# Expert loop: arms of the up projection in another order, and the last pass in the loop

## The edit

The three arms of the up projection stand in the order 192, 160, 128 rows instead of 128, 160, 192, so that the 128-row arm is the one directly in front of the down projection. The separate copy of the pass behind the loop is gone: the loop runs all 32 passes, and the transposes for the next pass stand under a branch that is not taken in pass 31. The matmuls that are executed, their order and their semaphores are the same.

```diff
                 for d in range(DN_CH):
                     if d == 1 and ahead:
-                        turn_x(p + 1, True)
+                        with pe.If(p < E_N - 1):
+                            turn_x(p + 1, True)
                     pe.wait_ge(lo_done, p * 4 + d + 1)
...
                 n = pe.value_load(over_row[0:1, bass.ds(p * 4 + 3, 1) if not isinstance(p, int) else slice(4 * p + 3, 4 * p + 4)], min_val=0, max_val=SEQ)
-                with pe.If(n < P + 1):
-                    up(p, P)
+                with pe.If(n > P + 32):
+                    up(p, PASS)
                 with pe.If(n > P):
                     with pe.If(n < P + 33):
                         up(p, P + 32)
-                with pe.If(n > P + 32):
-                    up(p, PASS)
+                with pe.If(n < P + 1):
+                    up(p, P)
                 down(p, n, ahead)
 
             turn_x(0)
-            with pe.Fori(0, E_N - 1) as p:
+            with pe.Fori(0, E_N) as p:
                 pe_pass(p, True)
-            pe_pass(E_N - 1, False)
```

## What the kernel has to compute

```python
def moe_ffn(h, router_w, router_b, w_up, b_up, w_down, b_down):
    logits = (h @ router_w + router_b).astype(jnp.float32)
    top_vals, top_idx = lax.top_k(logits, TOP_K)          # TOP_K = 4 of 32
    gates = jax.nn.softmax(top_vals, axis=-1)
    ...                                                   # rows grouped by expert
    def expert_block(args):
        tok, e = args
        xb = h[tok]
        up = xb @ w_up[e] + b_up[e]                       # 1024 -> 2048
        act = clamped_swiglu(up[:, :D_FF], up[:, D_FF:])
        return act @ w_down[e] + b_down[e]                # 1024 -> 1024
    ...                                                   # weighted, summed by token
```

## Where the time went without the edit

| what | value |
|---|---|
| median of three runs | 2887.48 us (2868.58 to 2911.60) |
| the profiled execution, its time | 2878.74 us |
| its span in the trace | 2876.8 us |
| TensorE matmul, busy | 2693.4 us (94% of the span) |
| VectorE, busy | 1355.5 us (47%) |
| ScalarE, busy | 879.1 us (31%) |
| share of TensorE in the chain that ended last | 92% |
| the 32 expert passes | from about 1290 us to 2839 us |

### One profiled run, no edit

How to read it: one execution, slowest core, us unless ns; L and a number is a source line. 1 busy time by engine, 2 the same in 40 slices (tenths; PEclk the granted TensorE clock), 3 DMA queues, 4 the chain that set the end, 5 groups by cost and what they waited for, 6 DMA issues and landing times.

```text
span 2876.8 us, 43871 instructions
## 1 busy us (share of the span) xinstructions
PE 2693.4 (94%) x16083; PEld 2314.4 (80%) x16084; DVE 1355.5 (47%) x2698; ACT 879.1 (31%) x1345; POOL 468.0 (16%) x519
## 2 busy tenths in 40 slices
PE   6998869999999999989999999999998999998994
PEld 4665547777778887959999999999998999997993
DVE  3133313333356663444665466564645565664444
ACT  2101022322345551312342333332323233432223
POOL 1455410000000000231111111211111111111100
PEclk9999979989989999969999999999999999999997
DMA  5301110000001113067898898997887889987853
GB/s 149 89 23 30 30 37 1 15 15 2 12 30 45 44 59 118 30 250 246 281 346 285 267 336 306 312 339 233 289 273 248 306 301 309 353 300 237 266 175 126
DMA packets 246057, 511.48 MB, mean 178 GB/s; under 512 B 31505, under 2 KB 63761, under 8 KB 245970
## 3 DMA queue, kind: packets, MB, share of 16 engines
q1 hardware_dynamic: 203664, 445.23, 43.7%
q0 software_dynamic: 22400, 51.29, 7.2%
q10 hardware_dynamic: 19906, 13.72, 1.8%
HBM read 475.92 MB, written 42.63 MB: 180 GB/s over the span
## 4 chain that ended last, share of the span: by engine, by line
PE 92%; DVE 3%; issue 2%; ACT 1%; DMA 1%; ACTq 1%; SPq 0%; DVEq 0%; POOL 0%; POOLq 0%
PE bank L1306 35%; PE bank L1940 5%; PE bank L1336 4%; PE bank L1337 4%; PE bank L1338 4%; PE bank L1221 4%; PE bank L1845 4%; PE bank L1988 3%; PE bank L1990 3%; PE bank L1989 3%; PE bank L1929 3%; PE bank L1809 3%; PE bank L1863 2%; PE bank L1962 2%; PE bank L1328 2%
## 5 line engine op out<-in xcount | busy, mean ns | idle before, releaser
L1306 PEld LDWEIGHTS bank<-arena,ring 128*128 128x128 f32 x4096 | 514.3, 192 | 14.3 <-issue 12.0
L1306 PE MATMUL bank<-arena,ring 128*128 128x128 f32 (+2 forms) x4096 | 516.1, 288 | 10.3 <-issue 10.3
L1306 PE MATMUL bank<-arena 128*128 128x128 f32 (+2 forms) x4096 | 512.8, 287 | 0.0
L1306 PEld LDWEIGHTS bank<-arena 128*128 128x128 f32 x4096 | 509.7, 191 | 0.0
L1118 DVE TENSOR_SCALAR arena<-bank,arena 128x192 f32<-128x192 f32 x512 | 189.4, 411 | 360.5 <-PE bank L1306 359.5
L1104 DVE TENSOR_TENSOR lo_arena<-arena,w_hi 128x2048 fp32r<-128x2048 f32 x128 | 292.0, 2281 | 0.0
L945 ACT ACTIVATE w_hi<-arena 128x2048 fp32r<-128x2048 f32 x128 | 242.6, 1895 | 0.0
L1336 PE MATMUL bank<-w_hi,act_hl 128*128 128x512 f32 x512 | 205.4, 401 | 22.2 <-issue 22.2
L1337 PE MATMUL bank<-w_hi,act_hl 128*128 128x512 f32 x512 | 202.3, 395 | 0.0
L1338 PE MATMUL bank<-lo_arena,act_hl 128*128 128x512 f32 x512 | 200.9, 392 | 0.0
L955 ACT ACTIVATE act_hl<-arena 128x384 fp32r<-128x384 f32 x128 | 67.0, 524 | 417.1 <-DVE arena L1133 417.1
(11 more groups left out here) (338 smaller groups left out, 4076.0 us busy)
## 6 DMA issues: line engine op xcount, KB each, us to landing
ring<-in_w_up_dram SPq DMA_DIRECT2D x128, 1024.0 KB, 7.3
arena<-in_w_up_dram SPq DMA_DIRECT2D x128, 1024.0 KB, 6.7
arena<-in_w_down_dram SPq DMA_DIRECT2D x128, 1024.0 KB, 5.9
ring<-in_w_in_dram SPq DMA_DIRECT2D x15, 1024.0 KB, 5.5
arena<-in_x_dram SPq DMA_DIRECT2D x16, 512.0 KB, 8.9
ring<-in_w_ssm_glu_dram SPq DMA_DIRECT2D x8, 512.0 KB, 4.4
ring<-in_w_attn_o_dram SPq DMA_DIRECT2D x4, 1024.0 KB, 5.2
ring<-in_w_out_dram SPq DMA_DIRECT2D x4, 1024.0 KB, 5.2
```

The source lines that it names most:

```text
L1306: ins = pe.matmul(bank[u % 4][:, a * PASS:a * PASS + rows], up_chunk(2 * m + k // 4)[:, k % 4, f:f + P], x_T[:, k, 0:rows], start=(k == 0) ...
```

## Measured

Slower: a run takes 5.6% more time than it did.

| | before | after |
|---|---|---|
| median of four executions | 2878.76 us (2868.58 to 2911.60) | 3046.74 us (3040.16 to 3047.84) |
| ratio, 95% interval | | 1.0558 (1.0467 to 1.0649) |
| span of the profiled execution | 2876.8 us | 3046.0 us |
| instruction fetches of 16 KB | 65 | 159 |
| stops in the expert passes put down to "issue" | 35.0 us | 166.1 us |

The account below looks back on a forecast made before the run. The prediction took TensorE to bound the expert stage, with only its idle gaps open to change. It summed 22.2 + 2.7 - 11 = 14 us less, 2887 - 14 = about 2873 us, range 2845 to 2902 us in 8 of 10 cases.

Parts of the forecast that it names:

- TensorE sets the pace: In the expert stage TensorE's up projection runs back to back, 28.58 us for a 128-row pass; only its idle moments can change.
- 18 narrow passes: Passes counted as taking the 128-row arm, 2304 / 128 = 18; before the change they jump over two arms ahead of down.
- the two stops of 11.1 us before: Ahead of down in two narrow passes, read as late instructions behind the jump; 22.2 us together should go.
- the term for what comes back ahead of up: Narrow passes now jump over two arms ahead of up; half of the large stops return there, 11 us.
- the entry of the separate copy: Gap ahead of up on entering the separate copy of pass 31; 2.72 us, should go.
- The way to the other side: Fetch doesn't follow the two-arm jump at the loop's top: 35 to 85 us lost; slower by over 2%, chance 0.07.

## Afterwards

### Why the prediction was wrong

The prediction said 2873 us (2845 to 2902), 14 us less than before; the measured time is 3046.74 us against 2878.76 us.

**The main cause.** TensorE's loop body is 1796 instructions, 112 KB (1796 counted in the built program, 64 bytes each by the estimate from the fetches), and a body of this size is kept from turn to turn only where it happens to lie right. The change added two instructions to the body, rearranged it and took away the copy behind it, and now the body is fetched again after each of the 13 passes with more than 128 rows that has a successor (159 instruction fetches of 16 KB against 65). TensorE stands still for 3 to 14.6 us each time: 166.1 us of stops in the expert passes against 35.0 us. Of the 169 us by which the traced execution grew, these stops are 131 us, longer matmul times at a lower granted clock (0.94 against 0.99 over the expert passes) 30 us, and waits for VectorE 9 us. With the body cut to 1275 instructions, by leaving one of three arms out, the changed kernel had no such stop and took 2918.56 us although its matmuls are wider; 124 matmul and weight-load instructions that never run, ahead of the loop, then changed it by 1.6 us. The same addition made the full-size changed kernel 296 us slower (3342.80 against 3046.74 us), and 14 such instructions made the kernel before 439 us slower (3312.69 against 2873.95 us). That the body is fetched again is read from the traces; that its size is the reason rests on the smaller body alone, at two places.

**Right:** that TensorE sets the pace and that the executed matmuls don't change. The group that it counted as 18 narrow passes is there, and so are the 12 of 160 rows.

**Right in kind:** the two stops of 11.1 us before were read as instructions that come late. Around each stood nine fetches of 16 KB, as around the stops after the change.

**Wrong, the step that failed:** the term for what comes back ahead of up. The prediction counted "half of the large stops as coming back there, 11 us", the length of one stop. 13 stops between passes came, 154 us. The two large stops ahead of down did go, as forecast, but the reasoning behind both terms, "the narrow arm runs straight into down, so the two stops of 22.2 us should go", took the jump in front of down for the cause of the stops. The jump is only where a loss that happened earlier is paid. What matters is whether the body is still there at the turn of the loop. If it is, jumps cost nothing visible in either order (16 of 18 narrow passes before the change, all passes with two arms). If it isn't, there is one wait for the top and one for each arm jumped over: 3.0 us with no arm, 8.1 to 9.9 us with one, 14.2 to 14.6 us with two. The stops before the change were a sign that the body had no room to spare, and the question to ask was its size in bytes, which no term of the sum contained.

The Trainium skill bears on this in "Runtime: NRT & Kernel Launch", section "Instruction fetch mechanics": it gives TensorE's instruction memory as 128 KiB, 2048 instructions, refilled in blocks of 256, with the next block fetched ahead. The traces agree with the blocks (14 packets of 16 KB over 3540 matmuls and weight loads) and are in keeping with the size: 1275 instructions stay at either of two places, and 1794 stayed for sixteen passes at one place, while with the loop moved on by 19 instructions TensorE stopped at 29 of 30 turns. The same section says in other sentences that the memory is only two lines, and that a taken branch to a place outside the current window of two pages has to wait for a fetch. For TensorE the trace of the kernel before differs: with no fetch from 1345 to 2120 us, its narrow passes jumped over two arms, some 1040 instructions or four blocks, and the loop went back over seven.

**Left out:** the clock, 30 us, and the waits for VectorE behind the stops, 9 us.

**Wrong, the entry of the separate copy (2.7 us less):** pass 31, now in the loop, came after a wide pass and waited 8.05 us.

**The way to the other side** was named in the right place, a fetch that doesn't follow the jump at the top of the loop, and was given 2920 to 2970 us. It was too small by half at its upper end (85 us of loss against 168 us): it took one late fetch, 1.9 to 4.8 us, in each narrow pass. A miss at the top costs 14.2 to 14.6 us for a narrow pass, and in the changed kernel it comes behind wide passes only (ahead of 8 narrow passes and 5 wide ones).

**Which part of the change does it.** The falling order alone cost 2.5% (2935.91 us), the loop with its branch alone 14.7% (3305.69 us), both together 5.6%. The parts don't add. My reading, which no run shows, is that the body, or the arms within it, lie differently in the blocks of 16 KB each time and are run through in different orders. Not settled is why the body is lost only behind wide passes and kept behind narrow ones, after the change (13 times), with the falling order alone (4) and before (2); whether the branch's two instructions or the missing copy behind the loop does the harm; and which instruction triggers the fetch that pushes the body out. A picture of mine in which the end of the body lay too close to a block's end forecast a gain from moving it by 129 instructions; the kernel got slower by 296 us.

### What to carry to other kernels

Count the bytes of a hardware loop's body before another arm, copy or branch goes into it (here 64 per instruction; a written matmul of up became four instructions, one of down two). Then look at the instruction queue's packets in the profile. In this kernel no packets during the loop meant that the body stayed, and two stops with nine packets each were the sign of a body at the edge, where small edits cost 2.5 to 16%. Dead instructions ahead of the loop are a cheap test: here they moved the time of the full-size body by 10 and 15%, and that of the smaller one by 0.1%. An arm can be traded for room: the two-arm kernel gives up 12 x 6.8 = 82 us of matmul time (41.6 against 34.8 us for a pass) and is 1.3% slower than the kernel before at its lucky place, but 12% faster than that kernel with its loop moved on by 19 instructions.

### What the runs showed of the hardware

A never-executed block of 7 transposes (14 instructions), with one value load and one branch, made a kernel of 2873.95 us take 3312.69 us. Where the loop's body is kept (no instruction fetch from 1345 to 2120 us before the change), TensorE's jumps over one or two arms of some 520 instructions (33 KB) cost nothing visible behind queued matmuls. Where it isn't, a single stop ahead of the up projection lasted up to 17.1 us, and in the changed kernel the up projection of 128 rows behind such a stop took 30.3 to 31.7 us instead of 28.6 us; behind one of them the granted clock was 0.50 from 1884 to 1886 us and 1.00 again from 1888 us.
